# The first tile's expert choice in two sets of four heads, and a new order of the beats around it

## The chip, the cores and the metric

The kernel runs on one core of a Trainium2 chip. The metric is device time in microseconds (us), the median of several executions of one program. Engines are named as in the profile: PE is TensorE, DVE is VectorE, ACT is ScalarE, POOL is GpSimd, SP is SyncE; the last computes nothing here and only issues DMAs.

## The reference, cut to what matters

The kernel computes one decoder layer for a prompt of 512 tokens and for 8 x 4 sampled tokens. The layer has a gated recurrence, a sparse attention (an index picks 128 keys for a prompt token), and a product-key expert layer (PEER). This last one fills most of the time:

```python
q = (xb @ w_q).reshape(n, PEER_HEADS, 2, PEER_HALF)            # 8 heads, two halves
s = einsum('nhcd,ckd->nhck', q, sub_keys)                      # 128 keys for each half
s1, i1 = top_k(s[:, :, 0], 16); s2, i2 = top_k(s[:, :, 1], 16)
cand = s1[..., :, None] + s2[..., None, :]                     # 256 pairs
top, pos = top_k(cand, 16)                                     # 16 experts of a head
g = softmax(top)                                               # over each head's 16
act = gelu(einsum('nhed,nd->nhe', u_tab[eid], xb))
out = einsum('nhe,nhed->nd', g * act, v_tab[eid])
```

So each token has 128 experts, and for each of them one row of u and one of v (1024 float32 each, 8 KB together) is fetched from a table of 16384 rows. Heads are independent of each other up to the last sum.

## The kernel before, in words

The 512 prompt tokens are four tiles of 128 tokens; the 32 sampled tokens are a fifth, small one. Earlier blocks of the program compute the modulation, the projections of the input and part of the recurrence; nothing in them changes. The last block, with which this case deals, does for each tile the attention, the output projection (`y`, 8 pieces of weights), the first normalisation (`norm`), the transposition of the rows (`flip`), the expert queries (`query`, 16 pieces of weights and two more steps that only finish), the choice of experts (`pick`), the spreading of the choice over the partitions (`spread`), the gathers and the expert sums.

**Gathers and beats.** A job is one expert column for 128 (token, expert) pairs: one indirect DMA of POOL brings 128 rows of 8 KB into one of 9 ring buffers (line 1494). DVE forms the dot products of the u halves with the tokens (line 2013), ACT applies gelu and the gate and writes a small diagonal matrix (lines 1815 to 1827), PE multiplies the v halves with it into the sum (line 1528). Two jobs make a beat; there are 272 beats, 64 for each prompt tile and 16 for the sampled one. A job's gather may begin when PE is done with the job 9 before it.

**The order by hand.** All other work is written by hand into the beats, as lists that all engines share: `put(first, per, steps)` places steps from beat `first` on, `per` of them in a beat. In each beat an engine first does its part of the expert work and then, in the order of the list, its parts of the steps of that beat. Beat -1 stands for everything ahead of the first gather. Each engine runs its queue strictly in order; semaphores join the engines, and no step is moved while the program runs.

**What stands around the change.** Beat -1 holds tile 0's attention, projection, normalisation and queries, its choice and its spreading. Into the queries and the choice the first 10 of 24 late pieces (`late`) are mixed: projections of the prompt's input that only tiles 1 to 3 and the sampled tile need, 0.5 MB of weights and 8 matmuls of 416 columns each, 16 instructions in the profile (line 1577). The other 14 late pieces are in beats 0 to 16 (0.8 in a beat); ACT evicts each one beat later (`lev`), DVE multiplies certain pairs two beats later (`lmul`, line 2222), and SP writes the results to device memory (lines 1373, 1376). Beside them are tile 1's two halves of the recurrence (`rec`, 0 and 1, lines 604 to 712), its index (`idx`), its choice of keys (`top`, two rounds in a beat), and from beat 21 on its attention (`att`), whose operands SP loads back from device memory (lines 1343, 1348) once every late piece is spilled. Then come tile 1's projection, normalisation, queries and choice up to beat 56, and tile 2's from beat 52 on.

**Queries and choice.** For a query piece PE multiplies the weights with the transposed tokens (line 1660), ACT copies the result (`qT`, line 1850), PE multiplies with the sub-keys (line 1670), ACT copies the scores (`s_r`, line 1856), DVE takes the best 16 (lines 2089 to 2093), and after each second piece the best pairs of the head (lines 2097 to 2106). Step k of `query` finishes piece k - 2 on DVE. The choice, `choose` (lines 2108 to 2139), turns positions into expert numbers in nine steps (six of them go over all candidates of all heads), subtracts the maximum, has ACT take the exponential (line 1949) and normalises. `spread` has PE move numbers and gates from tokens on partitions to (expert group, token) on partitions (line 1759), and DVE copies them out (lines 2262, 2263); its semaphore `e_ir` releases POOL, which waits for it at the first job of a tile (lines 1486 to 1494). The `h2r` steps have ACT load the tokens' rows once SP has stored them (line 1957).

After the spreading, partition group s (of four, 32 partitions each) holds heads 2s and 2s + 1 of 32 tokens. Job (m, g) takes expert column m of all four groups: m < 16 are heads 0, 2, 4 and 6, and m >= 16 heads 1, 3, 5 and 7. All of tile 0's gathers wait for the choice of all eight heads.

Of the kernel before, what the change touches and what calls it, by code (L numbers as in the profile page):

```python
# [22 lines left out]
ALU = mybir.AluOpType  # L23
ACT = mybir.ActivationFunctionType
AX = mybir.AxisListType

P = 128
# [27 lines left out]
D0 = 8  # L55
# [58 lines left out]
def program(nc, a, o):  # L114
# [1044 lines left out]
    ld_at = lambda n: 144 if n < 2 else 144 * (n // 2) + (80 if n % 2 == 0 else 144)  # L1159
# [61 lines left out]

    def att(t):
        return [("att", t, p) for p in range(7)]
# [4 lines left out]
    def picks(t):  # L1228
        return [("pick", t, k) for k in range(9)]
# [8 lines left out]
    EARLY = 10  # L1238
    mixed_in = []
    for n, st_ in enumerate(q0):  # L1240
        mixed_in.append(st_)
        if n >= 5 and n % 2 == 1:
            mixed_in.append(lates.pop(0))
    tail0 = []
    for st_ in picks(0):
        tail0.append(st_)
        if len(lates) > LATE - D0 - EARLY:
            tail0.append(lates.pop(0))
    put(-1, 1e9, *s0_, *att(0), *y0, *norms(0), ("flip", 0, 0), ("h2r", 0, 0), ("h2r", 1, 0), *mixed_in, ("rec", 0, 0), *tail0,
        ("spread", 0, 0), ("spread", 0, 1), ("rec", 1, 0))  # L1250
    first_beat = {d: int(i / 0.8) for i, (_, _, d) in enumerate(lates)}
    REC_AT = ((-1, 0), (-1, 1), (34, 36), (45, 50), (73, 83), (92, 97))
    for t, b in ((1, 10), (2, 52), (3, 106)):
        ix, tp, ys, qs = tile_steps(t)
        for n in (2 * t - 2, 2 * t - 1):
            if t > 1:
                put(REC_AT[n][0], 1, ("rec", n, 0))
# [16 lines left out]
        put(b7, 1, ("spread", t, 0), ("spread", t, 1))  # L1274
# [23 lines left out]
    for t in range(TILES):  # L1298
        put((58, 114, 168, 249)[t], 1.5, *[("fload", t, j) for j in range(3)])
# [6 lines left out]
    early_w = [s for s in beats[-1][:beats[-1].index(("rec", 0, 0))] if s[0] in ("y", "late") or s[0] == "query" and s[2] < 2 * PH]  # L1306
# [17 lines left out]
    with nc.Block() as block:  # L1324
# [154 lines left out]
        def _(pool):  # L1479
# [864 lines left out]
```

## Time and profile before

| | |
|---|---|
| median of 3 runs | 2482.73 us (2480.72 to 2504.57) |
| profiled execution, its own time (the span) | 2500.1 us |
| PE busy | 1805.1 us (72%), 8523 instructions |
| DVE busy | 1466.3 us (59%), 2978 instructions |
| ACT busy | 637.7 us (26%) |
| POOL busy | 636.9 us (25%) |
| DMA, mean over the span | 319 GB/s, 798.64 MB |
| gathers (POOL's queue) | 589.48 MB, 58.7% of the 16 engines' span |
| first gather, first dot product, last dot product | 686.90, 695.51 and 2483 us |

The shares are means over stages that differ: the first 690 us run without gathers, the rest with them, and within the beats the limit changes from beat to beat. So they only say that no engine is full throughout. What a beat is limited by is read from the order in time: when DVE begins the dot products of a beat, what it does between, and what it waits for. The profiled execution is 17.4 us longer than the median of the runs.

### The profile page before, as it was taken

What the parts mean: (1) busy time and instruction counts of PE and PEld (TensorE: products, weight loads), DVE (VectorE), ACT (ScalarE), POOL (GpSimd) and SP (SyncE); (2) the same over time, 40 slices, a digit from 0 to 9 for tenths busy, and PEclk for the clock granted to TensorE, in tenths of its full rate; (3) what the DMA queues carried; (4) which work ended last, traced back from release to release, by engine and by line L of the source; (5) the groups of instructions that cost most, each with busy time, mean ns of one, the idle gap of its engine ahead of it and who ended that gap; (6) DMA issues with size and microseconds to landing.
All of it is one profiled execution on the core that took longest, in us unless ns stands there. A gap on an engine that the chain in (4) does not pass through costs nothing. (4 is left out here: it accounts for less than half of the span.)

```text
span 2500.1 us, 26745 instructions
## 1 busy us (share of the span) xinstructions
PE 1805.1 (72%) x8523; PEld 1022.9 (41%) x8523; DVE 1466.3 (59%) x2978; ACT 637.7 (26%) x1985; POOL 636.9 (25%) x578
## 2 busy tenths in 40 slices
PE   5999989968889477656677747476445558779655
PEld 2878436646544144432334413234111114537311
DVE  1000124335656557998569998469946996353664
ACT  1000011011157333335232325122221123121232
POOL 0000000100032332223343233343424324342342
PEclk8999998668989686857779757678656676575566
DMA  9347515355498999969999997999999999999797
GB/s 319 116 176 283 198 48 176 108 176 176 144 394 319 377 382 394 389 236 390 386 422 422 337 410 301 354 424 421 381 323 418 406 387 395 386 419 383 297 421 285
DMA packets 206924, 798.64 MB, mean 319 GB/s; under 512 B 23929, under 2 KB 88281, under 8 KB 133826
## 3 DMA queue, kind: packets, MB, share of 16 engines
q0 software_dynamic: 81280, 589.48, 58.7%
q1 hardware_dynamic: 115730, 187.04, 21.4%
q10 hardware_dynamic: 9776, 20.43, 2.8%
q8 instruction: 69, 1.13, 0.2%
q14 instruction: 69, 0.57, 0.1%
HBM read 770.47 MB, written 28.63 MB: 320 GB/s over the span
## 5 line engine op out<-in xcount | busy, mean ns | idle before, releaser
L1494 POOL DMA_INDIRECT uv<-in_peer_uv,eidr x512 | 572.8, 1119 | 1335.2 <-PE PS L1528 1033.0
L2013 DVE CUSTOM_DVE_ANT_0 uv<-uv,h2r 128x1024 f32<-128x1024 f32 x544 | 666.8, 1226 | 395.7 <-DMA uv<-in_peer_uv,eidr 322.1
L1528 PE MATMUL PS<-uv,dg 128*32 128x512 f32 x2176 | 478.6, 860 | 436.7 <-ACT dg L1827 422.7
L1528 PEld LDWEIGHTS PS<-uv,dg 128*32 128x32 f32 x2176 | 89.6, 128 | 669.5 <-ACT dg L1827 579.2
L1815 ACT ACTIVATE acts<-dots 128x2 f32<-128x2 f32 x272 | 55.1, 203 | 1002.3 <-DVE dots L2013 999.9
L1660 PEld LDWEIGHTS PS<-h2T,wr 128*128 128x128 f32 x1280 | 199.1, 245 | 67.6 <-issue 47.5
L1660 PE MATMUL PS<-h2T,wr 128*128 128x128 f32 (+1 forms) x1280 | 210.7, 330 | 1.1 <-ACT h2T L1943 1.1
L1577 PE MATMUL PS<-htb,wr 128*128 128x416 f32 x384 | 148.5, 543 | 7.9 <-DMA wr<-in_w_late 4.6
L468 PE MATMUL PS<-hT,wb 128*128 128x272 f32 (+1 forms) x608 | 144.0, 399 | 2.9 <-PEq L136 2.9
L1827 ACT ACTIVATE dg<-fold,wts 128x32 f32<-128x32 f32 x544 | 140.8, 305 | 0.0
L468 PEld LDWEIGHTS PS<-hT,wb 128*128 128x128 f32 (+1 forms) x608 | 115.0, 190 | 34.5 <-issue 9.0
L1821 ACT ACTIVATE wts<-acts,gater 128x1 f32<-128x1 f32 x512 | 122.8, 287 | 8.4
L1577 PEld LDWEIGHTS PS<-htb,wr 128*128 128x128 f32 x384 | 75.5, 201 | 75.5 <-issue 71.1
L1600 PE MATMUL PS<-wr,mgt 128*128 128x128 f32 x512 | 77.1, 317 | 36.3 <-DMA wr<-in_w_oq 34.8
L1600 PEld LDWEIGHTS PS<-wr,mgt 128*128 128x128 f32 x512 | 72.3, 227 | 59.3 <-DMA wr<-in_w_oq 39.6
L523 DVE TENSOR_TENSOR ga<-ga,sg 128x512 f32<-128x512 f32 x2 | 1.4, 691 | 159.4 <-ACT sg L501 159.4
L463 PE MATMUL PS<-wb,hT 128*128 128x512 f32 x192 | 83.8, 595 | 0.0
L415 POOL DMA_DIRECT2D w_ada_p<-in_w_ada x16 | 8.5, 532 | 285.3 <-PE PS L424 235.2
L1815 ACT ACT_TABLE_LOAD x52 | 66.7, 1283 | 21.7 <-DVE dots L2013 20.8
L1615 PE MATMUL PS<-vrows,ident 58*128 58x512 f32 (+1 forms) x88 | 64.2, 889 | 3.6 <-DVE x1p L2069 3.6
L941 PE MATMUL PS<-hT,wl 128*128 128x416 f32 x128 | 53.3, 575 | 8.4 <-DMA wl<-in_w_late 8.4
L441 PEld LDWEIGHTS PS<-hT,wb 128*128 128x128 f32 x512 | 57.5, 192 | 3.4 <-issue 3.4
(377 smaller groups left out, 2242.3 us busy)
## 6 DMA issues: line engine op xcount, KB each, us to landing
wr<-in_w_oq SPq DMA_DIRECT2D x120, 512.0 KB, 8.9
wb<-in_w_in SPq DMA_DIRECT2D x15, 2048.0 KB, 10.0
w_ada_p<-in_w_ada POOLq DMA_DIRECT2D x16, 1024.0 KB, 8.0
wr<-in_w_late SPq DMA_DIRECT2D x24, 512.0 KB, 5.2
w_ada_b<-in_w_ada SPq DMA_DIRECT2D x8, 1024.0 KB, 24.0
h2r<-h_d ACTq DMA_DIRECT2D x32, 256.0 KB, 10.4
uv<-in_peer_uv,eidr POOLq DMA_INDIRECT x512, 13.5
kvr<-in_cache_kt SPq DMA_DIRECT2D x48, 128.0 KB, 12.1
```

The lines of the kernel that those rows point to most:

```text
L463: last = nc.tensor.matmul(bank(b0), hT[:, k, P * j:P * j + P], w, **fl)
L468: last = nc.tensor.matmul(bank(b0 + half, N // 2, m), w[:, lo:lo + m], hT[:, k, N // 2 * half:N // 2 * (half + 1)], **fl)
L1494: nc.gpsimd.indirect_dma_start(out=uv[j % RING][:, :], out_offset=None, in_=table, in_offset=bass.IndirectOffsetOnAxis(ids, 0)).then_inc(e ...
L1528: mm = nc.tensor.matmul(PS[row:row + ST, at:at + 512], dg[:, j % DR, :], uv[j % RING][:, D + 512 * half:D + 512 * half + 512], start=m == ...
L1577: last = nc.tensor.matmul(bank(4 + d % 2, BW), w[:, k, :], htb[:, k, :], start=k == 0, stop=k == KD - 1)
L1600: last = nc.tensor.matmul(SPAN(0, P * c, P * c + P, r), lhs, w[:, k, :], start=k == 0, stop=k == KD - 1)
L1615: last = nc.tensor.matmul(SPAN(b0, 512 * half, 512 * half + 512, r), lhs, vrows[0:VR, :], start=True, stop=True)
L1660: last = nc.tensor.matmul(bank(n % 2, r), w[:, k, :], h2T[:, k, 0:r], start=k == 0, stop=k == KD - 1)
L1815: nc.scalar.activation(acts[:, q % 2, :], dots[:, q % 2, :], ACT.Gelu).then_inc(e_act, 1)
L1821: nc.scalar.activation(wts[:, q % 2, j % GROUP:j % GROUP + 1], acts[:, q % 2, j % GROUP:j % GROUP + 1], ACT.Copy, scale=w).then_inc(e_wts, 1)
L1827: nc.scalar.activation(dg[:, j % DR, :], fold2[:, :], ACT.Copy, scale=wts[:, q % 2, j % GROUP:j % GROUP + 1]).then_inc(e_dg, 1)
L2013: c.step(nc.vector.tensor_tensor_reduce(out=uv[j % RING][:, 0:D], in0=uv[j % RING][:, 0:D], in1=h2r[:, q // HT % 2, g % 2, :], scale=1.0, ...
```

## The change

The choice of tile 0 is done in two sets, heads 0 to 3 and heads 4 to 7. `choose` takes a set u and works on half of the columns; `spread` of tile 0 has two steps, one for each set, and its matmuls place head s of the first set in columns 0 to 15 and head 4 + s of the second in columns 16 to 31 of partition group s. With that, jobs 0 to 31 of tile 0 need the first set alone. POOL and ACT wait for `e_ir` 1 ahead of job 0, and for 2 ahead of job 32; for all later tiles the counts are one higher (`chosen`).

The order of the beats changes with it. Beat -1 now holds only queries 0 to 9, the choice of the first set with two late pieces, its spreading, and queries 10 to 13 with two late pieces. The h2r loads stand behind query 2. Queries 14 to 17 are in beats 0 to 3, the second set's choice in beats 4 to 6 and its spreading in beat 7; 20 late pieces in place of 14 are in beats 1 to 24; the first two halves of the recurrence begin in beats 4 and 8. Tile 1's index moves from beat 10 to 19, its rounds of key choice are three in a beat, its attention starts in beat 27, its projection goes two pieces in a beat, and its spreading is in beat 59. Tile 2 starts 4 beats later (56) and makes up for it in the queries (1.25 in a beat). Tile 3 and what follows keep their beats.

```diff
-    put(-1, 1e9, *s0_, *att(0), *y0, *norms(0), ("flip", 0, 0), ("h2r", 0, 0), ("h2r", 1, 0), *mixed_in, ("rec", 0, 0), *tail0,
-        ("spread", 0, 0), ("spread", 0, 1), ("rec", 1, 0))
-    first_beat = {d: int(i / 0.8) for i, (_, _, d) in enumerate(lates)}
-    REC_AT = ((-1, 0), (-1, 1), (34, 36), (45, 50), (73, 83), (92, 97))
-    for t, b in ((1, 10), (2, 52), (3, 106)):
+    FRONT_Q = 10
+    first_picks, second_picks = picks(0, 0), picks(0, 1)
+    put(-1, 1e9, *s0_, *att(0), *y0, *norms(0), ("flip", 0, 0), *q0[0:3], ("h2r", 0, 0), ("h2r", 1, 0), *q0[3:FRONT_Q],
+        *first_picks[0:2], lates.pop(0), *first_picks[2:4], lates.pop(0), *first_picks[4:9], ("spread", 0, 0),
+        *q0[FRONT_Q:FRONT_Q + 2], lates.pop(0), *q0[FRONT_Q + 2:FRONT_Q + 4], lates.pop(0))
+    put(0, 1, *q0[FRONT_Q + 4:])
+    put(4, 3, *second_picks)
+    put(7, 1, ("spread", 0, 1))
+    first_beat = {d: 1 + int(i / 0.8) for i, (_, _, d) in enumerate(lates)}
+    REC_AT = ((4, 6), (8, 10), (37, 39), (46, 52), (77, 87), (96, 101))
+    for t, b in ((1, 19), (2, 56), (3, 106)):
...
-        put(b1, 2 if t == 1 else 2, *tp)
-        b2 = b1 + 9
-        put(b2, 1 if t == 1 else 0.75, *att(t))
-        b3 = b2 + (7 if t == 1 else 9)
-        put(b3, 1.5 if t == 1 else 1, *ys)
-        b4 = b3 + (6 if t == 1 else 8)
+        put(b1, 3 if t == 1 else 2, *tp)
+        b2 = b1 + (6 if t == 1 else 9)
+        put(b2, 1.2 if t == 1 else 0.75, *att(t))
+        b3 = b2 + (6 if t == 1 else 9)
+        put(b3, 2 if t == 1 else 1, *ys)
+        b4 = b3 + (4 if t == 1 else 8)
...
-        put(b5 + 1, 1.5 if t == 1 else 1, *qs)
-        b6 = b5 + (13 if t == 1 else 19)
+        put(b5 + 1, 1.5 if t == 1 else 1.25 if t == 2 else 1, *qs)
+        b6 = b5 + (13 if t == 1 else 16 if t == 2 else 19)
...
                     if j % PT == 0 and t < TILES:
-                        pool.wait_ge(e_ir, t + 1)
+                        pool.wait_ge(e_ir, chosen(t))
...
+                    elif j == SECOND:
+                        pool.wait_ge(e_ir, 2)
...
+                if m == FRONT_Q - 1 and t == 0:
+                    pe.wait_ge(e_ir, 1)
...
-                elif kind == "spread" and k == 0:
-                    pe.wait_ge(e_gn, t + 1)
+                elif kind == "spread":
+                    pe.wait_ge(e_gn, chosen(t) + k)
+                    halves = slice(k, k + 1) if t == 0 else slice(0, 2)
                     for g in range(GS):
                         for s in range(GS):
-                            last = nc.tensor.matmul(PS[ST * s:ST * s + ST, 1024 + 2 * ST * g:1024 + 2 * ST * g + 2 * ST],
-                                                    ident[:, ST * g:ST * g + ST], eg[:, :, ST * s:ST * s + ST], start=True, stop=True)
+                            out = PS[ST * s:ST * s + ST, 1024 + 2 * ST * g:1024 + 2 * ST * g + 2 * ST].rearrange("p (c u m) -> p c u m", c=2, u=2)
+                            rows = eg[:, :, :].rearrange("p c (u s m) -> p c u s m", u=2, s=GS)
+                            last = nc.tensor.matmul(out[:, :, halves, :], ident[:, ST * g:ST * g + ST], rows[:, :, halves, s, :], start=True, stop=True)
```

The rest of the diff gives `choose`, the copies of `spread`, the exponential and the waits their set, and moves the load of the last normalisation's vectors (`fload`) of tiles 0 and 1 from beats 58 and 114 to 61 and 116.

## Rows read from the trace of the kernel before

**Rows 1.** DVE in order of time: start, us, instructions, [idle before <-releaser]
```profile
555.06 1.22 DVE L2067 COPY h<-PS 128x1024 f32<-128x1024 f32 x1 [18.69 <-PE PS L1615]
...
588.66 0.29 DVE L2089 MAX8 w<-s_r 128x8 f32<-128x128 f32 x1 [17.87 <-ACT s_r L1856]
...
597.52 0.29 DVE L2089 MAX8 w<-s_r 128x8 f32<-128x128 f32 x1
...
604.40 0.30 DVE L2089 MAX8 w<-s_r 128x8 f32<-128x128 f32 x1
...
658.50 2.29 DVE L2123 TENSOR_TENSOR oneh<-posf,iota 128x2048 f32<-128x2048 f32 x1
...
683.89 0.28 DVE L2137 TENSOR_REDUCE zs<-eg 128x8 f32<-128x128 f32 x1 [10.83 <-ACT eg L1949]
...
695.51 1.23 DVE L2013 CUSTOM_DVE_ANT_0 uv<-uv,h2r 128x1024 f32<-128x1024 f32 x1 [8.88 <-DMA uv<-in_peer_uv,eidr]
```

**Rows 2.** Windows of the beats: us, busy us of each engine, granted clock, DMA share, GB/s
```profile
695.00:760.00 65.00, 55.12 (x312) 31.27 (x312) 45.11 (x83) 41.13 (x84) 17.43 (x15) 0.87 0.90 361
760.00:823.00 63.00, 62.73 (x256) 31.14 (x252) 40.97 (x85) 43.28 (x90) 23.13 (x20) 1.00 0.95 363
823.00:863.00 40.00, 10.88 (x49) 3.01 (x52) 14.39 (x32) 9.96 (x30) 12.08 (x10) 0.56 1.02 417
...
863.00:1439.40 576.40, 395.57 (x2200) 234.02 (x2192) 468.91 (x1054) 212.67 (x636) 182.41 (x168) 0.75 0.94 369
```

**Rows 3.** SP's queue in order of time, 820 to 866 us
```profile
827.99 0.37 SPq L1373 DMA_DIRECT2D mix_d<-stage  x1
...
843.13 0.58 SPq L1343 DMA_DIRECT2D qbt<-mix_d  x1
```

**Rows 4.** PE in order of time, 570 to 870 us
```profile
573.93 5.89 PE L1660 MATMUL PS<-h2T,wr 128*128 128x128 f32 x32 [1.11 <-ACT h2T L1943]
587.48 0.77 PE L1670 MATMUL PS<-skT,qT 128*128 128x128 f32 x2 [7.66 <-ACT qT L1850]
...
636.14 0.39 PE L1670 MATMUL PS<-skT,qT 128*128 128x128 f32 x2
...
662.12 19.43 PE L1577 MATMUL PS<-htb,wr 128*128 128x416 f32 x48 [4.58 <-DMA wr<-in_w_late]
684.79 1.08 PE L1759 MATMUL PS<-eg,ident 128*32 128x64 f32 x32 [3.24 <-DVE eg L2139]
...
701.54 2.14 PE L1528 MATMUL PS<-uv,dg 128*32 128x512 f32 x8 [7.37 <-ACT dg L1827]
...
714.26 7.55 PE L1577 MATMUL PS<-htb,wr 128*128 128x416 f32 x16 [3.34 <-ACT stage L1875]
...
750.92 8.24 PE L1577 MATMUL PS<-htb,wr 128*128 128x416 f32 x16
...
817.39 5.85 PE L1577 MATMUL PS<-htb,wr 128*128 128x416 f32 x16
...
860.79 2.07 PE L1543 MATMUL PS<-kTp,qbt 128*128 128x256 f32 x4 [22.53 <-DMA qbt<-mix_d]
```

**Rows 5.** DVE by line, 687:863 and 863:1439.4: count | busy, mean | idle
```profile
L2013 DVE CUSTOM_DVE_ANT_0 uv<-uv,h2r 128x1024 f32<-128x1024 f32 x44 | 53.9, 1225 | 22.6 <-DMA uv<-in_peer_uv,eidr 21.3
...
L2013 DVE CUSTOM_DVE_ANT_0 uv<-uv,h2r 128x1024 f32<-128x1024 f32 x168 | 205.9, 1225 | 80.4 <-DMA uv<-in_peer_uv,eidr 75.8
```

**Rows 6.** ACT's queue in order of time, ahead of the first query
```profile
583.33 3.68 ACTq L1957 DMA_DIRECT2D h2r<-h_d  x8
```

**Rows 7.** The page's list of costliest groups
```profile
L1815 ACT ACT_TABLE_LOAD x52 | 66.7, 1283 | 21.7 <-DVE dots L2013 20.8
```

**Rows 8.** PE by line, 687 to 823.3 us: 14 late pieces, 16.5 beats of sums
```profile
L1577 PE MATMUL PS<-htb,wr 128*128 128x416 f32 x223 | 87.9, 551 | 3.3 <-ACT stage L1875 3.3
...
L1528 PE MATMUL PS<-uv,dg 128*32 128x512 f32 x132 | 18.8, 632 | 7.6 <-ACT dg L1827 7.6
```

**Rows 9.** PE's query matmuls by line, 574 to 687 us: 16 pieces
```profile
L1660 PE MATMUL PS<-h2T,wr 128*128 128x128 f32 x256 | 34.9, 296 | 1.1 <-ACT h2T L1943 1.1
```

More of the change, by code:

```diff
@@ L1220, in put, with chosen @@
             beats[first + int(i / per)].append(s)
+    SECOND = PT // GS
+    def chosen(t):
+        return 1 if t == 0 else t + 2
     def att(t):
@@ L1226, in norms, with picks, experts_of @@
         return [("norm", t, k) for k in range(4)]
-    def picks(t):
-        return [("pick", t, k) for k in range(9)]
+    def picks(t, u=0):
+        return [("pick", t, 9 * u + k) for k in range(9)]
+    def experts_of(t, u):
+        if t == TILES:
+            return 0, JS
+        return (PT // 2 * u, PT // 2 * (u + 1)) if t == 0 else (0, PT)
     def tile_steps(t):
@@ L1237, in program @@
     lates = [("late", 0, d) for d in range(D0, LATE)]
[L1238 to L1248, printed above, removed]
-    put(-1, 1e9, *s0_, *att(0), *y0, *norms(0), ("flip", 0, 0), ("h2r", 0, 0), ("h2r", 1, 0), *mixed_in, ("rec", 0, 0), *tail0,
-        ("spread", 0, 0), ("spread", 0, 1), ("rec", 1, 0))
-    first_beat = {d: int(i / 0.8) for i, (_, _, d) in enumerate(lates)}
-    REC_AT = ((-1, 0), (-1, 1), (34, 36), (45, 50), (73, 83), (92, 97))
-    for t, b in ((1, 10), (2, 52), (3, 106)):
+    FRONT_Q = 10
[9 more added lines that the diff above has]
+    for t, b in ((1, 19), (2, 56), (3, 106)):
         ix, tp, ys, qs = tile_steps(t)
         for n in (2 * t - 2, 2 * t - 1):
-            if t > 1:
-                put(REC_AT[n][0], 1, ("rec", n, 0))
+            put(REC_AT[n][0], 1, ("rec", n, 0))
             put(REC_AT[n][1], 1, *[("rec", n, k) for k in range(1, 10)])
@@ L1269, in program @@
         put(b5, 1, ("flip", t, 0))
-        put(b5 + 1, 1.5 if t == 1 else 1, *qs)
-        b6 = b5 + (13 if t == 1 else 19)
+        put(b5 + 1, 1.5 if t == 1 else 1.25 if t == 2 else 1, *qs)
+        b6 = b5 + (13 if t == 1 else 16 if t == 2 else 19)
         put(b6, 2 if t == 1 else 1, *picks(t))
         b7 = b6 + (5 if t == 1 else 9)
-        put(b7, 1, ("spread", t, 0), ("spread", t, 1))
+        put(b7, 1, ("spread", t, 0))
         put(max(b5 + 2, GT * t - HT + 1), 1, ("h2r", 2 * t, 0))
@@ L1298, in program @@
     for t in range(TILES):
-        put((58, 114, 168, 249)[t], 1.5, *[("fload", t, j) for j in range(3)])
+        put((61, 116, 168, 249)[t], 1.5, *[("fload", t, j) for j in range(3)])
         put(GT * (t + 1), 1, *[("fin", t, k) for k in range(5)])
@@ L1305, in program @@
                 if kind in ("y", "late") or kind == "query" and k < 2 * PH]
-    early_w = [s for s in beats[-1][:beats[-1].index(("rec", 0, 0))] if s[0] in ("y", "late") or s[0] == "query" and s[2] < 2 * PH]
+    in_order = [s for q in range(-1, NG + 1) for s in beats[q]]
+    early_w = [s for s in in_order[:in_order.index(("rec", 0, 0))] if s in pieces_w]
     use_at, slot_at, nth_at, before = {}, {}, {}, {}
@@ L1810, in activations @@
                 if q % GT == 0 and t < TILES:
-                    act.wait_ge(e_ir, t + 1)
+                    act.wait_ge(e_ir, chosen(t))
                 elif q % GT == 0:
-                    act.wait_ge(e_gn, TILES + 1)
+                    act.wait_ge(e_gn, chosen(TILES))
+                elif q == SECOND // GROUP:
+                    act.wait_ge(e_ir, 2)
                 act.wait_ge(e_dot, GROUP * (q + 1))
@@ L1945, in step @@
                     query(t, k)
-                elif kind == "pick" and k == 7:
-                    cols = eg[:, 1, 0:PT if t < TILES else JS]
-                    act.wait_ge(e_g, t + 1)
+                elif kind == "pick" and k % 9 == 7:
+                    first, end = experts_of(t, k // 9)
+                    cols = eg[:, 1, first:end]
+                    act.wait_ge(e_g, chosen(t) + k // 9)
                     nc.scalar.activation(cols, cols, ACT.Exp).then_inc(e_ex, 1)
```

63 lines of the change are left out of this document (33 added, 30 removed).

## The prediction

> **What bounds the kernel now.** I first listed the dot products of the gather loop in order of time (two in a beat, 272 beats, the first at 695.51 [rows 1]) and noted what VectorE does between them, then read the same stretches on TensorE, and last the windows. Three regimes follow each other. From 574 to 823 us TensorE decides. It goes through the queries, 24 late projections (0.5 MB of weights and 16 matmul instructions each), two recurrence halves and the expert sums; in the last two stretches, 695 to 760 and 760 to 823, it is busy 55.1 of 65 and 62.7 of 63 us [rows 2]. At 823 comes a wall: VectorE multiplies the last late pair, SP can only then spill it (827.99), and the loads of tile 1's attention follow the spill (843.13) [rows 3]. TensorE waits 22.5 us for qbt and starts the attention at 860.79 [rows 4]. Up to 863 there have been 44 dots, 22 beats [rows 5]. From 863 to beat 106 (1439.4; 168 dots, 84 beats [rows 5]) VectorE is busy 469 of 576 us and the DMA engines 0.94 of the time, at 369 GB/s [rows 2]: most beats are as long as VectorE's steps, a few as long as two gathers beside weight loads.
>
> From beat 106 on both kernels hold nearly the same order, so the change is worth what beat 106 moves. Its own words move beat 0; whether beat 106 follows is decided at the wall.
>
> **Up to beat 0.** ScalarE has the h2r loads ahead of the first query and is held for the row store; the eight issues begin at 583.33 [rows 6], and TensorE waits 7.66 us for qT until 587.48 [rows 4]. In the new order three queries come first: two are done at 573.93 + 5.89 = 579.8 [rows 4], so the first top-16 starts near 581 in place of 588.66 [rows 1]. The row store also moves ahead on SP, as late 8's weights no longer wait in front of it; nothing waits for that. VectorE then needs 6.88 us for a head (597.52 to 604.40 [rows 1]); counting one short wait, four heads end near 610. The choice of four heads: the six large steps take 2.29 us on 2048 elements and would take 1.22 on 1024 (658.50, 555.06 [rows 1]), with the small ones 8.8 us: 618.5. The exponential (a table load is 1.28 us [rows 7]), normalising, spreading (1.08 us on TensorE [rows 4]) and two copies bring 622.6. The exponential no longer stands behind three late evictions, for which VectorE idled 10.83 us [rows 1]. The first dot came 8.9 us after the copies [rows 1]; here VectorE has two heads to finish first (2 x 6.88, and about 3 us until late 10 lets query 12 through): beat 0 starts near 640, 55 us earlier.
>
> **Beat 0 to the wall.** By 640 TensorE has less behind it than before at that time. 14 queries and 4 lates are done at 636.5 in the old trace [rows 4], in the new at about 642.8: **6.4 us behind**, since it idles while VectorE chooses. 20 lates follow in place of the old 20 after that point, so the moved lates are neither saved nor added; one costs 87.9 / 14 = 6.28 us among beats [rows 8]. Two queries of 2.18 us (34.9 / 16 [rows 9]) are in both sums. Added are the expert sums of more beats: the last late moves from beat 16 to beat 24, 8 beats at 18.8 / 16.5 = 1.14 us [rows 8], **9.1 us**. Idle time that can go: 4.58 + 3.24 + 7.37 + 3.34 = **18.5 us** [rows 4], the waits around the choice and the first gathers. New idle time: about 3 us in beats 0 and 1. Sum: 6.4 + 9.1 - 18.5 + 3 = 0. **The last late ends near 823, as before**, and the wall stands where it stood, at about 861. Bounds: -9 (half of the added sums in gaps, all idle time gone) to +9 (idle time as before less half).
>
> Hidden under TensorE there: the second choice (8.8 us on VectorE in beats 4 to 6, 2 us more in all for the split), four top-16 runs, a second exponential with its table load on ScalarE (busy 43 of 63 us [rows 2]). If that cover were gone the 9 us would show. The first recurrence load stands on ScalarE in beat 4 and waits for late 14; behind it are that beat's eviction and the next beat's activation, and for those TensorE's sums; by my order it is released as late 14 ends, with late 15 to cover it: 0, at most 4. GpSimd's new wait for the second set is at job 32, issued behind beat 12; the copies are in beat 7: 0. SP gets no new wait.
>
> The gain at the wall is therefore in beats, not in time: the attention of tile 1 starts in beat 27, where it started in beat 21. **Six beats are done that were still to do.**
>
> **From the wall to beat 106.** A beat with VectorE as its bound shrinks by its two dots, 2 x 1.225 us and the gaps: 2.5 [rows 5]. One with the DMA engines as its bound shrinks by two gathers of 128 rows x 8 KB = 1.05 MB, 5.0 us at the 417 GB/s of the wall [rows 2]. Where the six go, by the two orders:
> - attention of tile 1: one beat less, **-2.5**.
> - projection of tile 1: two less. There gathers and weights share the DMA engines, but the last weights must still arrive: between -5 and -10, **-7.5**.
> - between tile 1's normalisation and tile 2's projection: one more, **+2.5** (VectorE is the bound).
> - queries of tile 2: four less. VectorE has its top-16 runs in every beat there, so its price holds (at most -20): **-10**.
> - a new wait: the fourth half's loads are put in beat 46, ahead of beat 47, in which VectorE finishes the third half, for which they wait. Behind them on ScalarE are beat 47's activation and the score copy that VectorE's next top-16 needs: five issues at 3.68 / 8 = 0.46 us [rows 6], a table load and some copies, less one dot pair: **+3** (0 to 10).
>
> Sum -14.5 us, bounds about -37 (all six beats at 5, no wait, wall 9 earlier) and +9. The profiled execution spans 2500.1 us; with that it would span 2485.6. The runs' median, 2482.7, is 17.4 below that span; the predicted median is **2468**.
>
> **A rule against the change.** A late that stands among waits took up to 8.24 us where the usual one took 5.85 [rows 4]; the granted clock is 0.87 from 695 to 760 and 1.00 from 760 to 823 [rows 2], so part of the former ran at the lower of its two levels, 1.2 GHz. The sum takes the mean, 6.28. The Trainium skill, TensorE: Matmul & The Clock Gate, Part 1, has it that the slow clock is the default and steady activity lifts it. By that rule, with which the two windows agree, lates spread among beats would all lean to the slower price: the third rival.
>
> **Rivals.**
> 1. *The DMA engines are the bound behind the wall* (share 0.94 [rows 2]). Each of the six beats is then worth 5.0 us, 30, and the wall may come up to 9 earlier: 2443 to 2456. Against it: from 863 on the dots waited for data only 75.8 us in 576 [rows 5]. Chance 0.20. In the Trainium skill, DMA: Bandwidth & Descriptors, the specifications limit one core to about 358 GB/s from HBM, which would make six beats an estimated 35 us; the 417 of the wall shows more, and the measurement decides.
> 2. *The lead of beat 0 is kept whole*: 55 us, 2427. It needs lates that fit into idle TensorE time, and 62.7 of 63 us are taken. Chance 0.05.
> 3. *Slower*: the lates among beats run at the lower clock. At 8.24 us each, 20 x 1.96 = 39 us push the wall, and 39 - 14.5 = 25 is lost: 2507. It decides from 6.28 + 14.5 / 20 = 7.0 us for a late. For: the gaps at the sums in the first beats; against: from 760 on the queue left no gaps. Chance 0.11, partial forms included.
> 4. *It does not do what it says*: the first set is out early, but the six beats only fill the time before the wall, and the wall comes later by as much as they are worth (spill and loads among more gathers in flight, 33 us from 827.99 to 860.79 [rows 3, 4]): 2478 to 2490. Chance 0.14.
>
> My forecast has 0.50, with 2457 to 2482 as its own range. The range 2445 to 2492 leaves out most of rivals 2 and 3 and part of 1. 1% is 24.8 us, about what a measurement of this kernel can tell from no change. Faster by more: rivals 1 (0.17 of it) and 2, and the forecast's edge, 0.26; slower by more: half of rival 3 and some of what I don't see, 0.09; within: 0.65.
>
> **What would show it.** First gather near 623, first dot near 640; the last late ending within 9 us of 823; the attention of tile 1 starting within 9 us of 861, behind 28 beats; beat 106 between 1410 and 1440; a wait of VectorE for a score copy in beat 48. A late mean above 7 us, or a wall after 875, refutes the sum; beat 106 before 1412 speaks for the first rival.

## The result, and the profile after

Over 20 runs each the changed kernel takes 2485.55 us (median; 2476.19 to 2496.02) and the kernel before 2496.7 us (2480.72 to 2504.87). The ratio is 0.9963, 95% interval 0.9951 to 0.9976: about 9 us less, a small change that is clear of the noise. The profiled execution spans 2487.6 us (2500.1 before), and its last dot product ends 11.0 us earlier; as a run it took 2489.47 us, 4 us above its kernel's median, and the one before 2504.57, 8 us above.

VectorE of the changed kernel in order of time (start, us, instruction, idle time before it and what ended it): beat 0, the start of tile 1's attention, the score copy in beat 48, tile 3's first logits in beat 117.

```profile
640.46 1.23 DVE L2029 CUSTOM_DVE_ANT_0 uv<-uv,h2r 128x1024 f32<-128x1024 f32 x1
...
862.92 0.42 DVE L2045 TENSOR_TENSOR lg<-PS,bt 128x256 f32<-128x256 f32 x1 [18.67 <-PE PS L1552]
...
1015.52 0.29 DVE L2105 MAX8 w<-s_r 128x8 f32<-128x128 f32 x1 [2.18 <-ACT s_r L1871]
...
1506.30 0.69 DVE L2045 TENSOR_TENSOR lg<-PS,bt 128x512 f32<-128x512 f32 x1 [7.23 <-PE PS L1552]
```

Beat 0 begins at 640.46 where it began at 695.51 [rows 1], 55 us earlier. TensorE and SP's queue show how that lead ends:

```profile
827.32 5.85 PE L1586 MATMUL PS<-htb,wr 128*128 128x416 f32 x16
...
861.56 4.43 PE L1552 MATMUL PS<-kTp,qbt 128*128 128x256 f32 x8 [19.06 <-DMA qbt<-mix_d]
```

```profile
841.74 0.37 SPq L1380 DMA_DIRECT2D mix_d<-stage  x1
...
855.61 0.58 SPq L1350 DMA_DIRECT2D qbt<-mix_d  x1
```

The last late piece ends at 833.2 (before: 817.39 + 5.85 = 823.2 [rows 4]), the spill of its pair is issued at 841.74 (827.99 [rows 3]), 13.7 us later, and yet tile 1's attention starts at 861.56 (860.79 [rows 4]): its load lands 5.9 us after issue, where it took 17.7 us [rows 3, 4]. 28 beats are done there, not 22.

Windows of the changed kernel (us; busy us of each engine; granted clock, DMA share, GB/s): the first gathers to the last late piece and to the attention; from there to beat 106; to beat 118.

```profile
635.00:833.00 198.00, 186.67 (x845) 101.19 (x843) 130.66 (x284) 116.01 (x249) 48.63 (x48) 0.92 0.92 363
635.00:861.60 226.60, 191.29 (x870) 102.05 (x868) 141.43 (x307) 125.41 (x271) 55.20 (x54) 0.89 0.92 361
861.60:1416.90 555.30, 377.67 (x2108) 222.81 (x2109) 448.32 (x1021) 200.80 (x602) 167.86 (x157) 0.73 0.93 366
1416.90:1510.60 93.70, 51.27 (x212) 19.58 (x212) 80.40 (x132) 28.13 (x78) 25.57 (x25) 0.58 0.87 326
```

The kernel before, first gather to the attention, and beat 106 to 118:

```profile
690.00:860.80 170.80, 130.71 (x616) 65.97 (x614) 100.00 (x197) 94.38 (x203) 56.42 (x49) 0.85 0.94 373
1439.40:1519.40 80.00, 44.42 (x164) 11.11 (x164) 74.31 (x122) 23.88 (x77) 29.97 (x27) 0.58 0.95 379
```

Beat 106 comes at 1416.9, 22.5 us ahead of 1439.4; from there to beat 118 the new order takes 93.7 us, the old 80.0, and 8.8 us of lead are left. Of the 13.7 us lost there, VectorE is busy 6.1 us longer (80.40 against 74.31) and idle 7.6 us longer. Behind beat 118 the lead changes by 2 us.

What VectorE waits for from the start of the attention to beat 118 (us in total, times, longest), changed kernel:

```profile
DVE uv L2029 <- DMA uv<-in_peer_uv,eidr: 56.1, 25, 3.2
DVE lg L2045 <- PE PS L1552: 26.1, 3, 18.7
DVE scm_e L648 <- PE PS L679: 8.4, 2, 5.4
DVE w L2105 <- ACT s_r L1871: 6.1, 3, 2.8
DVE h L2083 <- PE PS L1624: 6.1, 1, 6.1
DVE PS L2169 <- PE PS L1537: 3.1, 1, 3.1
DVE lg L2070 <- ACT rel L1943: 3.0, 1, 3.0
DVE eidr L2281 <- PE PS L1773: 1.2, 1, 1.2
DVE st_e L662 <- PE PS L692: 1.2, 1, 1.2
```

and kernel before:

```profile
DVE uv L2013 <- DMA uv<-in_peer_uv,eidr: 75.8, 36, 3.4
DVE lg L2029 <- PE PS L1543: 24.1, 2, 21.8
DVE scm_e L648 <- PE PS L679: 5.1, 2, 4.2
DVE st_e L662 <- PE PS L692: 1.6, 1, 1.6
DVE h L2067 <- PE PS L1615: 0.8, 1, 0.8
DVE lg L2052 <- ACT rel L1928: 0.6, 1, 0.6
DVE h L2086 <- PE PS L1615: 0.3, 1, 0.3
DVE sq_e L667 <- ACT sq_e L628: 0.2, 1, 0.2
```

Leaving out the longest wait of the second row (the start of the attention itself), VectorE waits for TensorE 27.4 us instead of 10.1, for ScalarE 9.1 instead of 0.8, for gathers 56.1 instead of 75.8. With the 12 dots of six beats gone (12 x 1.27 us with their reads) the account is -15.2 - 19.7 + 17.3 + 8.3 = -9.3 us; the stretch itself shrank from 658.6 to 649.0.

### The profile page after: what moved, and what is told of

Same layout as the page of the kernel before. It is cut to its first block and busy times, and to the rows that moved or that the text cites. A ratio compares the mean times of both kernels' runs of the same rounds, so it can differ in the third digit from the quotient of the medians.

```text
span 2487.6 us, 26843 instructions
## 1 busy us (share of the span) xinstructions
PE 1796.7 (72%) x8555; PEld 1027.0 (41%) x8555; DVE 1468.7 (59%) x2994; ACT 656.3 (26%) x1999; POOL 617.7 (25%) x578
## 5 line engine op out<-in xcount | busy, mean ns | idle before, releaser
L1503 POOL DMA_INDIRECT uv<-in_peer_uv,eidr x512 | 552.4, 1079 | 1341.7 <-PE PS L1537 1110.7
L1537 PE MATMUL PS<-uv,dg 128*32 128x512 f32 x2176 | 470.1, 850 | 440.1 <-ACT dg L1842 417.9
L441 PEld LDWEIGHTS PS<-hT,wb 128*128 128x128 f32 x512 | 57.5, 192 | 3.4 <-issue 3.4
## 6 DMA issues: line engine op xcount, KB each, us to landing
wb<-in_w_in SPq DMA_DIRECT2D x15, 2048.0 KB, 10.1
h2r<-h_d ACTq DMA_DIRECT2D x32, 256.0 KB, 12.1
```

The source lines that it names most:

```text
L1503: nc.gpsimd.indirect_dma_start(out=uv[j % RING][:, :], out_offset=None, in_=table, in_offset=bass.IndirectOffsetOnAxis(ids, 0)).then_inc(e ...
L1537: mm = nc.tensor.matmul(PS[row:row + ST, at:at + 512], dg[:, j % DR, :], uv[j % RING][:, D + 512 * half:D + 512 * half + 512], start=m == ...
```

## The experiments

Readings of the profiled execution of each kernel. "Attention" is tile 1's first attention matmul, "beats" those whose dots lie ahead of it, "to 118" the time from it to the first dot of beat 118. The time from beat 118 to the last dot is not shown: it lies between 958.8 and 967.5 us in all of them, with no change made there. The changed kernel and the kernel before have 20 runs, the others 4 to 12; each ratio is to the kernel before as it ran beside that kernel (medians 2492.57 to 2496.7), so it is not the quotient of two medians of the table.

| kernel | median, us | ratio to before, 95% | last late ends | attention | beats | to 118 |
|---|---|---|---|---|---|---|
| before | 2496.7 | | 823.2 | 860.8 | 22 | 658.6 |
| changed | 2485.55 | 0.9963 (0.9951 to 0.9976) | 833.2 | 861.6 | 28 | 649.0 |
| before_h2r | 2487.53 | 0.9972 (0.9950 to 0.9995) | 814.2 | 851.6 | 22 | 657.6 |
| half_lates_before | 2466.12 | 0.9879 (0.9845 to 0.9912) | 790.8 | 833.6 | 22 | 656.6 |
| half_lates_after | 2466.25 | 0.9881 (0.9843 to 0.9918) | 803.4 | 837.1 | 28 | 650.2 |
| six_lates_front | 2502.92 | 1.0036 (1.0018 to 1.0054) | 819.3 | 874.7 | 28 | 651.0 |
| lates_denser | 2487.6 | 0.9965 (0.9949 to 0.9981) | 809.9 | 855.2 | 28 | 649.0 |
| att1_later | 2498.17 | 1.0015 (0.9994 to 1.0037) | 821.0 | 862.6 | 31 | 648.8 |
| att1_earlier | 2476.87 | 0.9926 (0.9904 to 0.9949) | 820.6 | 851.6 | 25 | 647.6 |
| fload1_earlier | 2478.31 | 0.9932 (0.9906 to 0.9958) | 822.3 | 851.8 | 28 | 648.1 |
| fload1_114 | 2485.07 | 0.9959 (0.9944 to 0.9975) | 822.1 | 851.1 | 28 | 648.8 |
| rec3_load_later | 2482.49 | 0.9948 (0.9927 to 0.9968) | 831.3 | 860.8 | 28 | 648.2 |
| rec5_earlier | 2488.02 | 0.9968 (0.9946 to 0.9991) | 833.3 | 862.5 | 28 | 654.6 |
| tile2_earlier | 2476.04 | 0.9924 (0.9898 to 0.9949) | 820.1 | 849.2 | 28 | 644.6 |
| waits_cut | 2468.4 | 0.9901 (0.9876 to 0.9927) | 823.9 | 852.6 | 28 | 637.4 |
| earlier_and_cut | 2481.39 | 0.9946 (0.9927 to 0.9965) | 815.4 | 846.3 | 25 | 649.5 |

Seven of these (changed, both fload1, rec3, rec5, tile2, waits_cut) have one order up to beat 26. Their last late piece ends at 820 to 824 four times and at 831 to 833 three times, and the attention starts 28.4 to 29.5 us behind it in all seven. Their first query, ahead of everything that the change moves, already starts anywhere between 570.3 and 576.4 us. So differences of 10 us in the absolute times, and several us in the medians, are not the edit's; "to 118" is read instead. It too has a spread: 649.0 to 651.0 us in the four kernels with the new order unchanged behind the attention, 656.6 to 658.6 in the three with the old one.

**Where the 55 us of lead go.** The late pieces on TensorE were my first theory: if they set the start of the attention, halving them must leave more of the lead. These two kernels leave out half of each late sum.

```diff
-                for k in range(KD):
-                    last = nc.tensor.matmul(bank(4 + d % 2, BW), w[:, k, :], htb[:, k, :], start=k == 0, stop=k == KD - 1)
+                for k in range(0, KD, 2):
+                    last = nc.tensor.matmul(bank(4 + d % 2, BW), w[:, k, :], htb[:, k, :], start=k == 0, stop=k == KD - 2)
```

> Kernel before with every late piece computed over four of its eight chunks of the model dimension (the late columns of keys, values and gates are then incomplete, so the output is not the reference's; loads, evictions, spills and all waits are as before). Each late takes about 3 us of TensorE instead of 5.9. Pair with the same edit of the changed kernel; what counts is the difference of the two. Theory A (the late pieces on TensorE, and the spill and load behind them, set when tile 1's attention starts, so that most of the 55 us of earlier start is used up while TensorE works them off): both kernels reach that attention earlier, this one by 15 to 40 us.

> Changed kernel with the same edit: late pieces over four of eight chunks, late columns incomplete. Theory A: with TensorE's part of each beat halved, more of the earlier start of the gathers survives at tile 1's attention, and the difference changed minus before grows from -11 us to between -20 and -45. Rival B (the order behind tile 1's attention takes away whatever lead there is): the difference stays at -11, within 5 us.

Measured: both gain, 30 and 19 us, and the difference does not grow: 2466.25 against 2466.12. The attention starts 27.2 us earlier in one, as theory A has it, and 24.5 in the other, 3.5 us later in the changed order. Theory A's growth to 20 or more missed. Rival B's -11 is not decided: with four runs each the two ratios have intervals of 8 us to either side, and in the profiles the changed order still ends 6.0 us earlier. The windows from first gather to attention, of half_lates_before:

```profile
672.00:833.60 161.60, 100.03 (x505) 47.68 (x503) 99.96 (x197) 94.14 (x203) 52.58 (x49) 0.75 0.99 397
```

and of half_lates_after:

```profile
629.00:837.00 208.00, 141.29 (x702) 71.94 (x700) 142.01 (x310) 125.09 (x271) 59.18 (x55) 0.81 0.98 398
```

With TensorE's load halved, the DMA engines are busy 0.98 to 0.99 of the time, where they were at 0.94 and 0.92 in the two kernels themselves, and in half_lates_after TensorE now waits for the weights of the late pieces:

```profile
PE PS L1586 <- DMA wr<-in_w_late: 20.1, 4, 7.4
```

In the changed kernel that wait is 6.2 us. So halving put another limit in TensorE's place, and its miss does not speak against TensorE in the whole kernels. The order does put more bytes ahead of the attention, 226.6 x 361 = 81.8 MB against 170.8 x 373 = 63.7 MB (us x GB/s of the windows): 12 gathers of 1.05 MB, six late pieces' weights of 0.5 MB that were loaded ahead of the first gather, and other loads. But that these bytes use up the lead is not shown: from beat 0 to the attention VectorE of the changed kernel waits for no gather at all, while TensorE is busy 186.7 of 198.0 us up to the last late piece.

**Beats ahead of the attention.** Four edits change how many beats or late pieces stand there, and a fifth gives the kernel before one part of the change.

```diff
-    first_beat = {d: 1 + int(i / 0.8) for i, (_, _, d) in enumerate(lates)}
+    first_beat = {d: 1 + i for i, (_, _, d) in enumerate(lates)}      # lates_denser
-        b2 = b1 + (6 if t == 1 else 9)
+        b2 = b1 + 9                                                    # att1_later, with queries of tile 1 two in a beat
```

> Changed kernel with one late piece in each of beats 1 to 20 instead of twenty in beats 1 to 24 (four in five beats). Theory A (tile 1's attention starts 29 us behind the last late piece, unless the 27 beats ahead of it, done near 842 us, are later): the last late piece ends 8 to 14 us earlier, the attention starts near 850, the end comes 8 to 12 us earlier. Rival F (the beats ahead of the attention are the bound, by gathers that the DMA engines deliver): the last late piece comes earlier, the attention and the end do not, within 3 us.

Measured: nearer to rival F. The last late piece ends at 809.9, 10 to 23 us earlier than with the order unchanged, but the attention starts at 855.2, between the two groups of that order (849 to 853 and 861 to 863), and the median is 2 us from the changed kernel's. Its load in SP's queue and its start on TensorE:

```profile
834.18 0.58 SPq L1350 DMA_DIRECT2D qbt<-mix_d  x1
```

```profile
855.17 1.22 PE L1552 MATMUL PS<-kTp,qbt 128*128 128x256 f32 x2 [14.64 <-DMA qbt<-mix_d]
```

The load took 21.0 us, and gathers moved 6.5 MB beside it; in the changed kernel no gather moved a byte during the load, and it took 5.9. The beats are not what comes last here: the dots of the 28th end near 841.

> Changed kernel with tile 1's attention, projections, norms and flip three beats later (attention from beat 30, not 27), its queries two to a beat so that its choice stands where it did; recurrence half 2 three beats later, half 3's load in beat 51. VectorE waits 18.7 us for this attention in the changed kernel, behind 28 beats. Theory A (tile 1's attention starts at the later of two: 29 us behind the last late piece, and when the beats ahead of it are done): the attention starts where it did (861.6, as far as TensorE's clock allows: 29 us behind the last late piece, within 3) with 31 beats done instead of 28, and the time from there to the end is 7.6 us shorter (three beats' dots, 2.5 us each), 1604, if no other wait grows; with half 3's wait gone up to 3 more. Rival E (waits for TensorE and ScalarE take back what dots are saved, as they did with 16.9 and 8.3 us between the kernel before and the changed one): the time from the attention to the end stays within 3 us of 1611.6.

Measured: 31 beats ahead, the attention at 862.6 though the last late piece ended at 821.0 (41.6 us behind it, not 29), the load 17.2 us (845.43 to 862.60), again beside gathers. "To 118" stays at 648.8, so the six dots saved were lost in other waits (10.14 us in beat 63 for TensorE's sums alone). The median is 12.6 us above the changed kernel's. Theory A missed on both counts; rival E is right about the stretch behind.

> Changed kernel with late pieces 12 to 17 taken back out of the beats: each stands behind one of queries 4 to 9, ahead of the first set's choice; everything else keeps its order. Theory A: the first beat begins 30 to 36 us later than in the changed kernel (640.5), but the last late piece ends and tile 1's attention starts within 6 us of before this edit (29 us behind the last late piece), and the end is within 6 us. Rival D (the start of the beats as such carries through): the end is 20 to 33 us later.

```diff
-... *q0[3:FRONT_Q],
+... *q0[3:4], *[s for st in zip(q0[4:FRONT_Q], [lates.pop(0) for _ in range(6)]) for s in st],
```

Measured: beat 0 35.6 us later (676.1), yet the last late piece ends at 819.3, no later than with the order unchanged. So some 36 of the 55 us of lead are the time of six late pieces (6 x 6.14 = 36.8 us, priced below) that moved behind the first gather and are still done ahead of the attention: this part of theory A holds. The attention, though, starts at 874.7, and the kernel is 17 us slower than the changed one, nearer to rival D. Here the 28 beats come almost last. TensorE waits 1.78 us for the load, which took 29.0 us (issued at 845.69), behind the last beat's sums:

```profile
870.81 2.14 PE L1537 MATMUL PS<-uv,dg 128*32 128x512 f32 x8 [3.34 <-ACT dg L1842]
874.73 0.79 PE L1552 MATMUL PS<-kTp,qbt 128*128 128x256 f32 x1 [1.78 <-DMA qbt<-mix_d]
```

In these beats the time is VectorE's, with two dots and three rounds of key choice each. From 842.4 to 871.1 it is busy 27.2 of 28.7 us and waits for no gather:

```profile
842.40:871.10 28.70, 10.99 (x44) 2.15 (x48) 27.24 (x69) 6.64 (x30) 13.53 (x11) 0.50 1.02 421
```

So the attention starts at the later of two: the chain from the last late piece (spill and load, 28 us and more, by what the load runs beside), and the beats ahead of it. The early gathers are needed so that 28 beats fit there at all; they do not bring the attention forward.

> Changed kernel with one late piece in each of beats 1 to 20 (lates_denser) and everything from tile 1's index to tile 2's spread three beats earlier, so that 25 beats lie ahead of tile 1's attention, not 28; recurrence half 1 works at 1.5 steps a beat. In lates_denser the last late piece ended at 809.9 and the attention started at 855.2, since its load took 20.9 us beside running gathers. Theory G (DMA engines, 0.92 to 0.99 busy from the first gather to this attention in every kernel, set its start by the bytes ahead of it; three beats are six gathers of 1.05 MB, 17 us at the 368 GB/s measured there): the attention starts near 839, 16 us earlier than in lates_denser; the time to the end grows by 1.4 to 2.5 us for each of the three beats (1611.6 to 1616 to 1620), so the end comes 8 to 12 us earlier. Rival H (the queue of late pieces, spill and load sets it, beats ahead of it are free): the attention starts at 855 within 4 us, the end is 4 to 8 us later.

```diff
-    for t, b in ((1, 19), (2, 56), (3, 106)):
+    for t, b in ((1, 16), (2, 53), (3, 106)):      # recurrence and last norm of these tiles 3 beats earlier too
```

Measured: 8.7 us less than the changed kernel in the median, by another way than theory G has it. The last late piece ended at 820.6, not near 810, and the attention started 31 us behind it, at 851.6: 12 us later than forecast, and within rival H's band. The load took 8.5 us, which G explains and H does not. "To 118" did not grow by three beats but stood at 647.6, with 9.6 us less waiting for TensorE and 6.7 less for ScalarE. How much the earlier load and the other places of the steps each give in this order stays open.

> Kernel before with one part of the change alone: the two requests for the first hidden rows stand behind query 2 on ScalarE, not ahead of query 0, so that TensorE need not wait 7.7 us for the score copies of the first queries behind the wait for the stored rows. Theory A (TensorE's queue ahead of tile 1's attention is the bound): the last late piece and tile 1's attention come 5 to 7 us earlier, and so does the end. Rival B: the end within 1.5 us of the kernel before.

```diff
-... ("h2r", 0, 0), ("h2r", 1, 0), *mixed_in, ("rec", 0, 0), ...
+... *mixed_in[0:3], ("h2r", 0, 0), ("h2r", 1, 0), *mixed_in[3:], ("rec", 0, 0), ...
```

Measured: 0.9972, about 7 us less (1 to 12); TensorE's wait of 7.66 us is gone, the first gather comes 6.4, the last late piece 9.0 and the attention 9.2 us earlier in the profile. Theory A holds: TensorE's wait for the first queries is carried to the end. By the medians this part alone gives most of what the whole change gives; what the two sets and the new order of beats add to it (0.9963 against 0.9972) these runs can't tell from nothing.

**Behind the attention.** Here the question was which of the new order's waits take back the lead.

> Changed kernel with tile 1's three last-norm steps one beat earlier (115 instead of 116), so that they no longer stand directly ahead of tile 3's first logits in TensorE's queue. Reference points: in the changed kernel VectorE waits 7.2 us in beat 117 for these logits, in the kernel before 2.4 us; beat 118 begins at 1510.6 us, the last beat's dots end 11.0 us ahead of the kernel before, the median is 2485.55 us. Theory A (VectorE is the bound from beat 85 to beat 118, so a wait of its own there goes into the end in full): the wait falls to 2.5 us, beat 118 begins near 1506, total 4 to 5 us less (about 2481). Rival B (the DMA engines set the end by the bytes they move, the order of steps is indifferent): the wait may go, but the end stays within 1 us of the changed kernel's.

> Changed kernel with tile 1's last-norm steps back at beats 114 and 115, where the kernel before has them. One beat earlier was not enough: the third pair of L1636 still stood ahead of tile 3's logits and VectorE waited 6.6 us. Theory A (from beat 85 to 118 VectorE waits for no gather, so a wait there is carried to the end in full): the wait in beat 117 falls from 7.2 us to 2.5, the stretch from beat 106 to beat 118 from 93.7 us to 89, and the time from tile 1's attention to the end from 1611.6 us to 1607 (within 3). Rival C (the place of these steps is not the cause): the wait stays above 6 us.

```diff
-        put((61, 116, 168, 249)[t], 1.5, *[("fload", t, j) for j in range(3)])
+        put((61, 115, 168, 249)[t], 1.5, *[("fload", t, j) for j in range(3)])   # fload1_114: 114
```

Measured: the wait in beat 117 falls from 7.23 only to 6.6 and 5.46 us, "to 118" by 0.9 and 0.2. Theory A missed in both, and rival C by half a us. The median of fload1_earlier is 7 us below the changed kernel's, that of fload1_114 0.5: with this little changed behind the attention, a median 7 us lower is no sign of an edit's worth. TensorE in fload1_114:

```profile
1476.09 3.78 PE L1636 MATMUL PS<-vrows,ident 64*128 64x512 f32 x4 [3.16 <-DVE gater L2282]
1481.07 3.78 PE L1636 MATMUL PS<-vrows,ident 64*128 64x512 f32 x4 [1.20 <-ACT vec L1983]
...
1494.37 1.12 PE L1552 MATMUL PS<-kTp,qbt 128*128 128x512 f32 x2
```

The first of the three groups now waits for tile 2's spread (3.16 us for VectorE's copy), which the new order has one beat later than the old, and the other two stand behind it. The place of this one step was not the cause; that the whole row of steps ahead of it was is an inference, which waits_cut bears out below.

> Changed kernel with the load of recurrence half 3 in beat 48 instead of 46, so that ScalarE waits for half 2's merge (beat 47) behind the score copies and not ahead of them. Reference: VectorE waits 3.3 us in beat 48 for a score copy. Theory A: that wait goes, everything behind it comes 3 us earlier, total -3 (-2 to -4). Rival B: 0, since between beats 60 and 84 VectorE waits for gathers (14 and 23 us in beats 60 to 79 and 80 to 99) and would only wait longer for them.

```diff
-    REC_AT = ((4, 6), (8, 10), (37, 39), (46, 52), (77, 87), (96, 101))
+    REC_AT = ((4, 6), (8, 10), (37, 39), (48, 52), (77, 87), (96, 101))   # rec5_earlier: (46, 52) and (96, 99)
```

Measured: the wait in beat 48 is gone, and beat 54 comes 4.0 us earlier against beat 28; by beat 85 2.7 us of that are lost again, 2.4 of them in longer waits for gathers between beats 60 and 85 (39.2 instead of 36.8), and "to 118" is 0.8 less, inside its spread of 2. That is nearer to rival B.

> Changed kernel with the nine working steps of recurrence half 5 two beats earlier (99 to 107 instead of 101 to 109), so that 4.8 us of VectorE's time (two groups of L662 at 2.8 and 2.0, as far as the traces split them) stand ahead of beat 106 instead of behind it. Theory A (VectorE is busy without a pause from beat 85 to 118, so where in that stretch a step stands is indifferent): beat 106 begins 4 to 5 us later, beat 118 and the end at the same time, within 1.5 us. Rival C (the lead at beat 106 is real and is given back because these steps now stand behind it): beat 106 stays at 1417, beat 118 and the end come 4 to 5 us earlier.

Measured: beat 106 5.2 us later, as theory A has it, so about that much of the lead there was work only postponed; rival C is out. But beat 118 came 6.5 us later: ScalarE now has a step of the half, with two table loads of 1.28 us, ahead of its copy of tile 3's index rows, and VectorE waits 7.4 us for them where it waited 3.0.

> Changed kernel with tile 2's eight output projections in four beats (76 to 79) instead of eight, and everything of tile 2 behind them four beats earlier (norms 80 to 83, queries from 86, choice 101 to 109, spread 110). Reference: in beats 77 to 84 VectorE waits 4 to 6 us a beat for gathers, 34 us in all; norms are 11 us of its work. Theory A (VectorE-bound and DMA-bound stretches alternate, and the end gains what VectorE work is moved from a stretch that it fills into one in which it waits): the norms lie in the waits, the four beats behind the choice are shorter, total -8 us (-4 to -12). Rival B (DMA engines bound by their bytes): within 1.5 us. Rival C (only what stands behind beat 106 counts): four choice steps of 2.3 us less behind it, -9, with no change of the waits in beats 80 to 83.

```diff
-        put(b3, 2 if t == 1 else 1, *ys)
-        b4 = b3 + (4 if t == 1 else 8)
+        put(b3, 2 if t < 3 else 1, *ys)
+        b4 = b3 + (4 if t < 3 else 8)
```

Measured: 0.9924, 9.5 us below the changed kernel; in the profile "to 118" is 4.4 less, at the lower edge of theory A; the rest of the median is within what fload1_earlier showed without a cause. From beat 60 to 85 VectorE waits 22.8 us for gathers instead of 36.8, but behind it 11.0 instead of 0.3.

> Changed kernel with three edits behind tile 1's attention: tile 2's projections in four beats and what follows them four beats earlier (tile2_earlier), half 3's load in beat 48 (rec3_load_later), tile 1's last norm at beat 112, two beats behind tile 2's spread. From tile 1's attention to the last dot the changed kernel takes 1611.6 us, tile2_earlier 1603.9. Theory A (VectorE's waits for TensorE and ScalarE there go into the end): the wait in beat 117 falls from 7.2 us below 3, that in beat 48 goes, the time from the attention to the end is 1597 to 1602, the total 0.990 to 0.992 of the kernel before. Rival E (they only stand in place of waits for gathers, which grow by as much): 1604 to 1612.

Measured: 0.9901 (0.9876 to 0.9927), 17 us below the changed kernel and 27 below the kernel before; its interval is clear of the changed kernel's. "To 118" is 637.4, 11.6 less; that is the part to be put down to the edits. VectorE's waits there:

```profile
DVE uv L2029 <- DMA uv<-in_peer_uv,eidr: 57.5, 27, 4.0
DVE lg L2045 <- PE PS L1552: 21.6, 3, 19.1
DVE h L2083 <- PE PS L1624: 7.7, 2, 3.9
DVE lg L2070 <- ACT rel L1943: 5.4, 1, 5.4
DVE scm_e L648 <- PE PS L679: 3.1, 1, 3.1
DVE PS L2169 <- PE PS L1537: 3.1, 1, 3.1
DVE eidr L2281 <- PE PS L1773: 1.2, 1, 1.2
```

For TensorE 17.6 us (27.4 in the changed kernel), for ScalarE 5.4 (9.1), for gathers 57.5 (56.1): -9.8 - 3.7 + 1.4 = -12.1. Removed together, these waits go into the time and are not replaced by gather waits: theory A, against E. One caution: 4.5 of the 9.8 us lie in beats 37 and 42, which no edit touched, and the gathers took 3.9 of them back ahead of beat 60. The cleaner comparison is with tile2_earlier, which has the first of the three edits: the other two take 8.2 us of waits out (7.23 to 2.30 in beat 117, 3.3 in beat 48), and "to 118" falls by 7.2.

> att1_earlier with tile 2's projections in four beats and what follows them four beats earlier still, tile 1's last norm at beat 110. Theories A and G together: the attention near 839, 1603 to 1609 us from there to the end, the total 15 to 20 us less than the changed kernel's 2485.55. Rivals E and H together: no less than the changed kernel's.

Measured: 2481.39, 4 us less than the changed kernel where 15 to 20 were expected, and the rivals had no gain. The last late piece and the attention came earlier still (815.4, 846.3), but "to 118" is 649.5: at beat 106, where choice, recurrence half 5 and tile 3's index now meet, VectorE waits 8.0 us for ScalarE in four places. Joining the two gains set a third step in the way; that this alone took them back is not shown.

## Why the prediction was right or wrong

Two steps failed: the base from which the effect was subtracted, and the step that let beat 106 stand for the end. A third, the new waits behind the attention, was put at 3 us and measured 25.6.

**The base.** 14.0 of the 17.5 us between 2468 and 2485.55 are not the change's: I took -14.5 from the median shown, 2482.7 of three runs, and over 20 runs the kernel before has 2496.7. The profiled execution (2500.1 span) lay nearer to that. The sentence that put the span 17.4 us above the median and the forecast under the latter is the first step that failed; the span forecast ahead of it, 2485.6, is 2.0 us from the measured 2487.6. The effect itself was forecast as -14.5 and is -9 by the ratio, -11.0 in the profile.

**Up to beat 0:** right: 640.46 for "near 640". The 7.66 us of TensorE's wait for the first queries, one item of that paragraph, turned out to be most of the gain (before_h2r).

**The last late piece** "near 823, bounds 9": 833.2, one us outside, and 820 to 833 over the seven executions of this order. TensorE's granted clock was 0.92 between 635 and 833, and 0.94 to 0.96 in the four early ones. The late pieces themselves were sized rightly, at 6.14 us on the mean:

```profile
L1586 PE MATMUL PS<-htb,wr 128*128 128x416 f32 x328 | 125.9, 539 | 6.3 <-DMA wr<-in_w_late 6.2
```

328 instructions are 20.5 pieces, 125.9 / 20.5 = 6.14 (6.28 before [rows 8]), far from the third rival's 7.0. By the rule of the Trainium skill, TensorE: Matmul & The Clock Gate, Part 1, as the prediction weighed it, late pieces spread among beats would have become slower; on the mean they did not. The term that was too small is the new idle time, put at about 3 us: from beat 0 to the last late piece TensorE waited 11.1 us, 6.2 of them at one place for a late piece's weights.

**The start of the attention** "at about 861, behind 28 beats": 861.56 and 28, but by luck, as errors cancel: the late piece 10 us later and the spill another 3.8 us behind it, the load 11.8 us faster than I carried over from the kernel before. In the four early executions the attention starts at 849 to 853. Up to the last late piece the reason I gave, TensorE, fits the trace (186.7 of 198 us busy). Behind it I had taken the load as a constant, and it took 5.9 to 29.0 us by what ran beside it.

**From the attention to beat 106:** six beats were priced by VectorE, and their dots are indeed gone (-15.2). The term that was mis-sized is the new waits: +3 for ScalarE in beat 48 (measured 3.3 there) stood for all of them, and they are 25.6 us up to beat 118, against 19.7 us less waiting for gathers.

**"From beat 106 on both kernels hold nearly the same order"** failed outright. The lead was 22.5 us there, more than the 14.5 forecast, as four of the nine steps of recurrence half 5 and one more choice step stood behind it; 13.7 us were given back by beat 118, 6.1 as work that had only been postponed and 7.6 in waits (7.23 in beat 117 where the old order has 2.37, and 3.0 for tile 3's index rows where it has 0.6). Rows of beats 106 to 118 of both orders would have shown it: I compared beat numbers of tile 3 and not of what else is put there.

**The rivals.** The first (5 us a beat behind the attention) is out: "to 118" is 657.6 us on the mean of the three kernels with the old order behind the attention, 649.8 of the four with the new one unchanged there, so the new order with its six beats less is worth 7.8 us there, 1.3 for a beat. The second and third did not come. The fourth gave the time, 2478 to 2490, but its mechanism (the attention later by what the beats are worth) did not show at 28 beats; at 31 it did, by some 11 us against executions with their last late piece as early.

## What to carry to other kernels

A lead at the front is worth what the next place where all queues meet lets through: work that is moved behind the first beat but must still be done ahead of that place comes back there (36 of 55 us here), and the load that must land there costs by what runs beside it. Compare two orders over a whole stretch, from one meeting point to a step that both hold with nothing postponed behind it, and sum each releaser's waits. Moving a single step paid at most 0.9 us here; waits removed together paid 11.6. Test each part of a change by itself: the smallest one gave most of this gain. And a base of three runs is not one to subtract single microseconds from.

## What the runs showed of the hardware

- One order of work ended its late pieces in two groups, 820 to 824 and 831 to 833 us, with TensorE's granted clock at 0.94 to 0.96 and at 0.92 from about 630 us up to there; the start of tile 1's attention moved with it.
- The same load of tile 1's operands took 5.9 us when no gather ran beside it, 8.5 with few left, and 17 to 29 beside running gathers.
- The DMA engines kept 422 GB/s over 60 us of gathers and weights:

```profile
1640.00:1700.00 60.00, 40.12 (x229) 24.18 (x228) 42.52 (x106) 14.23 (x65) 24.89 (x22) 0.78 1.01 422
```

The Trainium skill, DMA: Bandwidth & Descriptors, Bandwidth, gives 425 GB/s for a large transfer of a single core, and this trace agrees with 422, above the share of 358 that the prediction weighed.
